# Two transformer blocks on one core: inversions of the first mixer in another order, parameters of the first norm turned late

## What was changed

At the start: a semaphore of its own for the unit matrix and one for the norm gains; a small transpose of the gains alone ahead of the first norm; all other parameters' transposes and the bias product go to the end of the first feed-forward; the input is loaded in two halves; four products of ones are run on TensorE at the start, and a square root of one column on ScalarE. In the mixer: the splits of the first output weights (units 26, 27 and out_split(2, 3)) move from ahead of the inversions and from level 1 to level 5 and behind the last level; the bonus comes after the scaling of ar; the convolution's taps go inside the levels, and each level's keep_products now stands ahead of the level's sums on VectorE; level 5 writes its first halves alone and the transposed ones follow in last_level; two of the four last copies go to ScalarE.

```diff
--- before.py
+++ after.py
@@ -122,6 +122,8 @@
         p_loaded = sem("p_loaded")
+        ident_loaded = sem("ident_loaded")
+        gains_loaded = sem("gains_loaded")
         p_loaded_pool = sem("p_loaded_pool")
@@ -184,6 +186,7 @@
         eps_set = []
+        ones_set = []
@@ -192,6 +195,13 @@
             eps_set.append(done("dve", dve.memset(eps[:, 1:2], LN_EPS / ALPHA ** 2)))
+            ones_set.append(done("dve", dve.memset(arena[:, 0:HALF], 1.0)))
+        @block.tensor
+        def _(pe):
+            pe.wait_ge(dve_done, ones_set[0])
+            for _ in range(4):
+                pe.matmul(bank[7][:, :], arena[:, 0:P], arena[:, 0:HALF], start=True, stop=True)
@@ -251,11 +261,6 @@
-        @block.scalar
-        def _(act):
-            act.dma_start(tab[0:32, :], a["rel_bias_2"]).then_inc(p_loaded, 16)
-            act.dma_start(onehot[:, :], a["c_onehot"]).then_inc(p_loaded, 16)
         consts = ((block_ones, "c_block_ones"), (level, "c_level"), (level0_t, "c_level0_t"), (upper, "c_upper"),
@@ -266,48 +271,65 @@
+        early = 5
         @block.scalar
         def _(act):
-            act.dma_start(ident[:, :], a["c_ident"]).then_inc(p_loaded, 16)
+            act.dma_start(ident[:, :], a["c_ident"]).then_inc(ident_loaded, 16)
             act.wait_ge(prow_zero, 1)
-            for tile, row, n, src, width in rows[0::2]:
+            tile, row, n, src, width = rows[0]
+            act.dma_start(prow[row:row + n, tile, 0:width], src).then_inc(gains_loaded, 16)
+            act.wait_ge(dve_done, eps_set[0])
+            act.activation(junk[:, :], eps[:, 0:1], ACT.Sqrt)
+            for tile, row, n, src, width in rows[1:early]:
                 act.dma_start(prow[row:row + n, tile, 0:width], src).then_inc(p_loaded, 16)
...
             pool.wait_ge(prow_zero, 1)
-            for tile, row, n, src, width in rows[1::2]:
+            for tile, row, n, src, width in rows[early:]:
                 pool.dma_start(prow[row:row + n, tile, 0:width], src).then_inc(p_loaded_pool, 16)
-        def parameter_columns():
+            pool.dma_start(tab[0:32, :], a["rel_bias_2"]).then_inc(p_loaded_pool, 16)
+            pool.dma_start(onehot[:, :], a["c_onehot"]).then_inc(p_loaded_pool, 16)
+        def gain_columns():
...
             def _(pe):
-                pe.wait_ge(p_loaded, 16 * (len(rows[0::2]) + 3))
-                pe.wait_ge(p_loaded_pool, 16 * len(rows[1::2]))
-                for tile in range(3):
-                    ins = pe.transpose(bank[0][:, tile * P:tile * P + P], prow[:, tile, :], ident[:, :])
-                ins.then_inc(pcol_in, 1)
-                pe.wait_ge(bias_in, 1)
-                pe.matmul(bank[1][0:16, 0:384], tab[:, :], onehot[:, :], start=True, stop=True).then_inc(bias_done, 1)
+                pe.wait_ge(ident_loaded, 16)
+                pe.wait_ge(gains_loaded, 16)
+                pe.transpose(bank[0][:, 0:48], prow[0:48, 0, :], ident[0:48, 0:48]).then_inc(pcol_in, 1)
...
                 dve.wait_ge(pcol_in, 1)
-                dve.tensor_copy(pcol[:, :, :], bank[0][:, 0:3 * P].rearrange("p (a b) -> p a b", a=3)
-                                ).then_inc(pcol_done, 1)
+                dve.tensor_copy(pcol[:, 0, 0:48], bank[0][:, 0:48]).then_inc(pcol_done, 1)
+        def parameter_products(pe):
+            pe.wait_ge(p_loaded, 16 * (early - 1))
+            pe.wait_ge(p_loaded_pool, 16 * (len(rows) - early + 2))
+            for tile in range(3):
+                ins = pe.transpose(bank[4][:, tile * P:tile * P + P], prow[:, tile, :], ident[:, :])
+            ins.then_inc(pcol_in, 1)
+            pe.wait_ge(bias_in, 1)
+            pe.matmul(bank[5][0:16, 0:384], tab[:, :], onehot[:, :], start=True, stop=True).then_inc(bias_done, 1)
+        def parameter_columns():
...
             def _(dve):
+                dve.wait_ge(pcol_in, 2)
+                dve.tensor_copy(pcol[:, 0, 48:P], bank[4][:, 48:P])
+                dve.tensor_copy(pcol[:, 1:3, :], bank[4][:, P:3 * P].rearrange("p (a b) -> p a b", a=2)).then_inc(pcol_done, 1)
                 dve.wait_ge(bias_done, 1)
-                dve.tensor_scalar(bias_row[:, :], bank[1][0:16, 0:384], 8.0, None, ALU.mult).then_inc(bias_done, 1)
+                dve.tensor_scalar(bias_row[:, :], bank[5][0:16, 0:384], 8.0, None, ALU.mult).then_inc(bias_done, 1)
...
             def _(pool):
-                pool.wait_ge(pcol_done, 1)
+                pool.wait_ge(a_used, 12)
                 for dst, name in consts:
@@ -319,19 +341,12 @@
-        x_loaded = sem("x_loaded")
+        x_loaded = [sem("x_loaded0"), sem("x_loaded1")]
...
         def _(sp):
-            sp.dma_start(x[:, :, :], a["x"][0].rearrange("(t p) d -> p t d", p=P)).then_inc(x_loaded, 16)
-        @block.scalar
-        def _(act):
-            act.wait_ge(x_loaded, 16)
-        @block.vector
-        def _(dve):
-            dve.wait_ge(x_loaded, 16)
+            for t in range(NT):
+                sp.dma_start(x[:, t, :], a["x"][0, t * P:t * P + P, :]).then_inc(x_loaded[t], 16)
@@ -590,7 +605,7 @@
             if base == 0:
-                parameter_columns()
+                gain_columns()
                 load_constants()
@@ -651,6 +666,8 @@
                 def _(act):
+                    if counts["xp"] == 0:
+                        act.wait_ge(x_loaded[t], 16)
                     for h in range(2):
@@ -675,7 +692,7 @@
                 def _(dve):
-                    dve.wait_ge(p_loaded, 16 * (len(rows[0::2]) + 3))
+                    dve.wait_ge(ident_loaded, 16)
             update_rows(0, 0)
@@ -977,6 +994,8 @@
                     down_rows(pe, 2, t, h)
+                if B0 == 0:
+                    parameter_products(pe)
                 down_ready(pe, i + 1, 1)
@@ -999,6 +1018,8 @@
                 last_downs(pe)
+            if B0 == 0:
+                parameter_columns()
             root_table()
@@ -1436,7 +1457,7 @@
             evacuate(9)
-            split(23, 24)
+            split(23, 24, 25)
@@ -1455,19 +1476,18 @@
             conv_input(1)
-            split(25, 26)
...
             def _(dve):
-                dve.wait_ge(pe_done, m["rkrsum"])
-                for i in range(2):
-                    m["bonus"] = done("dve", dve.tensor_tensor(bonus[:, 2 * i:2 * i + 2, :], two(2 + i), v[:, 2 * i:2 * i + 2, :],
-                                                               ALU.mult))
                 V(dve, dve.tensor_tensor(bt[:, :, :], bt[:, :, :], kk[:, :, :], ALU.mult))
...
                                                                    ALU.mult, ALU.mult))
+                dve.wait_ge(pe_done, m["rkrsum"])
+                for i in range(2):
+                    m["bonus"] = done("dve", dve.tensor_tensor(bonus[:, 2 * i:2 * i + 2, :], two(2 + i), v[:, 2 * i:2 * i + 2, :],
+                                                               ALU.mult))
                 dve.wait_ge(dve_done, m["ar"])
@@ -1485,9 +1505,6 @@
                 m["vtoks"] = done("act", act.activation(vtok[:, 1, :], bank[1][:, :], ACT.Copy))
-            split(27)
-            conv_taps(0)
-            conv_taps(1)
@@ -1504,6 +1521,7 @@
                         if c:
+                            pe.wait_ge(dve_done, m["bonus"])
                             pe.wait_ge(pt_read, R0 + 15)
@@ -1612,10 +1630,8 @@
                         else:
-                            dve.tensor_tensor(XP[0:64, g, 0, :, :], new[0:64, 0, :, :], XP[0:64, g, 0, :, :], ALU.add)
-                            for q in parts:
-                                m["x", g] = done("dve", dve.tensor_tensor(XT[q, g, :, q], new[q, 1, :, :], XP[q, g, 1, :, :],
-                                                                          ALU.add))
+                            m["low", g] = done("dve", dve.tensor_tensor(XP[0:64, g, 0, :, :], new[0:64, 0, :, :], XP[0:64, g, 0, :, :],
+                                                                        ALU.add))
@@ -1623,7 +1639,7 @@
                     for g in range(4):
-                        pe.wait_ge(dve_done, m["x", g])
+                        pe.wait_ge(dve_done, m["low", g])
                         if g >= 2:
@@ -1637,6 +1653,13 @@
+                @block.vector
+                def _(dve):
+                    for g in range(4):
+                        new = bank[2 + g][:, :].rearrange("p (n h c) -> p n h c", n=2, h=4)
+                        for q in (higher, lower):
+                            m["x", g] = done("dve", dve.tensor_tensor(XT[q, g, :, q], new[q, 1, :, :], XP[q, g, 1, :, :], ALU.add))
                 if filler:
@@ -1644,14 +1667,22 @@
                         pe.wait_ge(act_done, m["ys", g])
+                        pe.wait_ge(dve_done, m["x", g])
                         for h in range(4):
...
-                @block.vector
-                def _(dve):
-                    for g in range(4):
+                @block.scalar
+                def _(act):
+                    for g in (1, 3):
```

(50 more changed lines are left out.)

## The computation

```python
def _rmsnorm(x, gain, eps=NORM_EPS):
    xf = x.astype(jnp.float32)
    y = xf * lax.rsqrt(jnp.mean(xf * xf, axis=-1, keepdims=True) + eps)
    return (y * gain.astype(jnp.float32)).astype(x.dtype)

def _swiglu(h, w_gate, w_up, w_down):
    return (jax.nn.silu(h @ w_gate) * (h @ w_up)) @ w_down

def _conv_rwkv_mixer(h, w_in, conv_w, mu_shift, w0, w_up, a0, a_up, g_up,
                     k_k, k_a, r_k, ln_w, ln_b, w_out):
    p = h @ w_in
    ...
    gate_b, gate_c, h_in = jnp.split(p_conv, 3, axis=-1)
    y_conv = gate_b * _short_conv(gate_c * h_in, conv_w)
    ...
    # per step and head: S = S * w + (S a) b^T + v k^T;  y = S r
    y = _rwkv7_scan(r_h, decay_h, k_h, v_h, -kk, kk * a_h)
    y = (y - mu) * lax.rsqrt(var + RWKV_GN_EPS) * ln_w + ln_b
    y = y + jnp.sum(r_h * k_h * r_k, axis=-1, keepdims=True) * v_h      # the bonus
    y_rwkv = y.reshape(B, T, RWKV_WIDTH).astype(h.dtype) * g
    return jnp.concatenate([y_conv, y_rwkv], axis=-1) @ w_out

def first_block(x, ...):
    for layer in range(DEPTH):
        g = norm_gains[layer]
        x = x + 0.5 * _swiglu(_rmsnorm(x, g[0]), ffn_w_gate[layer, 0], ffn_w_up[layer, 0], ffn_w_down[layer, 0])
        h = _rmsnorm(x, g[1])
        x = x + mixer(h)
        x = x + 0.5 * _swiglu(_rmsnorm(x, g[2]), ffn_w_gate[layer, 1], ffn_w_up[layer, 1], ffn_w_down[layer, 1])
```

## The kernel as it stood

| | before |
|---|---|
| time, median of 3 (lowest to highest) | 2246.75 us (2246.24 to 2247.04) |
| profiled execution: its time, its span | 2241.44 us, 2239.5 us |
| PE busy, share of the span | 2139.8 us, 96% |
| DVE, ACT, POOL busy | 70%, 55%, 8% |
| chain that ended last | PE 86%, DVE 7%, ACT 5%, DMA 1% |

### Its profile

The page is one execution under the profiler, slowest core; times in us unless marked ns, Lnnn a source line. Parts: engine busy times, 40 slices in busy tenths (PEclk is TensorE's granted clock), DMA queues, the critical chain, the costliest instruction groups (busy, mean ns, idle before and its releaser), DMA issues.

```text
span 2239.5 us, 36935 instructions
## 1 busy us (share of the span) xinstructions
PE 2139.8 (96%) x13279; PEld 1823.1 (81%) x13279; DVE 1565.0 (70%) x2481; ACT 1224.4 (55%) x1736; POOL 187.7 (8%) x185
## 2 busy tenths in 40 slices
PE   7999988999999988999999998799999999999996
PEld 6888878888888876788888878578888888977885
DVE  6666683777677665577677665868779765778766
ACT  6555721655565556565465545955546554346552
POOL 1001041000000011000000001001002000521000
PEclk9999998999999998999999999999999999999998
DMA  7665530566576632487756635047656663536762
GB/s 225 194 182 138 142 96 1 166 191 191 147 202 192 177 97 66 133 246 209 219 171 194 190 100 174 1 150 216 195 170 188 197 183 108 161 126 184 213 181 75
DMA packets 474480, 358.06 MB, mean 160 GB/s; under 512 B 13660, under 2 KB 440056, under 8 KB 474392
## 3 DMA queue, kind: packets, MB, share of 16 engines
q1 hardware_dynamic: 470112, 344.83, 52.3%
q0 software_dynamic: 3808, 11.83, 1.7%
q10 hardware_dynamic: 472, 0.20, 0.0%
HBM read 355.73 MB, written 1.07 MB: 159 GB/s over the span
## 4 chain that ended last, share of the span: by engine, by line
PE 86%; DVE 7%; ACT 5%; issue 1%; DMA 1%; POOL 0%; DVEq 0%; ACTq 0%; POOLq 0%
PE bank L931 29%; PE bank L957 21%; PE bank L933 15%; PE bank L478 4%; PE bank L428 4%; DVE lo_a L351 2%; ACT arena L2735 1%; PE bank L3071 1%; PE bank L1161 1%; PE bank L3109 1%; PE bank L602 1%; PE bank L585 1%; DVE stat L738 1%; DVE x_res L560 1%; PE bank L2976 1%
## 5 line engine op out<-in xcount | busy, mean ns | idle before, releaser
L931 PE MATMUL bank<-act_split,hi_a 128*128 128x512 f32 x2816 | 1001.8, 398 | 3.4 <-DVE act_split L637 3.4
L933 PE MATMUL bank<-act_split,lo_a 128*128 128x256 f32 x2816 | 789.9, 280 | 0.0
L351 DVE TENSOR_TENSOR lo_a<-raw_a,hi_a 128x1024 fp32r<-128x1024 f32 x484 | 582.9, 1243 | 132.4 <-ACT hi_a L345 128.5
L931 PEld LDWEIGHTS bank<-act_split,hi_a 128*128 128x128 f32 x2816 | 529.0, 188 | 133.9 <-issue 5.0
L345 ACT ACTIVATE hi_a<-raw_a 128x1024 fp32r<-128x1024 f32 x484 | 495.6, 1055 | 115.3 <-PE bank L933 57.1
L933 PEld LDWEIGHTS bank<-act_split,lo_a 128*128 128x128 f32 x2816 | 531.6, 189 | 7.0 <-issue 0.7
L899 DVE TENSOR_REDUCE hf<-bank 128x256 f32<-128x512 f32 x176 | 121.5, 690 | 311.2 <-PE bank L933 311.2
L868 ACT ACTIVATE hi_b<-raw_b 128x1024 fp32r<-128x1024 f32 x176 | 186.4, 1059 | 197.4 <-PE bank L957 197.4
L957 PE MATMUL bank<-hi_b,h_hi 128*128 128x512 f32 x704 | 276.6, 393 | 0.5
L957 PE MATMUL bank<-lo_b,h_hi 128*128 128x512 f32 x704 | 275.9, 392 | 0.0
L957 PE MATMUL bank<-hi_b,h_lo 128*128 128x512 f32 x704 | 274.0, 389 | 0.0
(11 more groups left out here) (468 smaller groups left out, 2490.4 us busy)
## 6 DMA issues: line engine op xcount, KB each, us to landing
raw_a<-in_ffn_w_gate SPq DMA_DIRECT2D x176, 512.0 KB, 5.2
raw_a<-in_ffn_w_up SPq DMA_DIRECT2D x176, 512.0 KB, 6.2
raw_b<-in_ffn_w_down SPq DMA_DIRECT2D x176, 512.0 KB, 3.5
raw_a<-in_hgrn_w_in SPq DMA_DIRECT2D x32, 512.0 KB, 4.7
raw_a<-in_even_w_in SPq DMA_DIRECT2D x24, 512.0 KB, 4.3
raw_a<-in_nsa_w_in SPq DMA_DIRECT2D x16, 512.0 KB, 4.6
raw_a<-in_even_w_out SPq DMA_DIRECT2D x8, 512.0 KB, 4.1
raw_a<-in_odd_w_out SPq DMA_DIRECT2D x8, 512.0 KB, 4.1
```

The source lines that it names most:

```text
L351: dve.tensor_tensor(lo_a[:, slot, :], raw_a[:, slot, :], hi_a[:, slot, :].bitcast(F32), ALU.subtract).then_inc(a_lo_done, 1)
L931: pe.matmul(parts[:, :].rearrange("p (m t) -> p m t", m=2), hi_a[:, n % 4, w], act_split[:, :, k, :], start=(k == 0), stop=False)
L933: return pe.matmul(parts[:, 0:T], lo_a[:, n % 4, w], act_hi[:, k, :], start=False, stop=(k == KC - 1))
```

## Measured

Change in run time: -1.2%.

| | before | after |
|---|---|---|
| time, median (lowest to highest) | 2246.89 us (2246.24 to 2247.30) | 2216.53 us (2216.07 to 2220.28) |
| ratio, with its 95% interval | | 0.9881 (0.9863 to 0.9899) |
| profiled execution: its time, its span | 2241.44 us, 2239.5 us | 2216.07 us, 2214.0 us |

The change makes the kernel 1.2% faster. The ratio stands for 22.7 to 30.8 us; the two profiled executions differ by 25.5 us in span, the two medians by 30.4 us.

The account below looks back on a forecast made before the run. TensorE, 96% busy over the span, was taken to starve in two stretches, the start and the first mixer. 2246.75 - 4.5 (start) - 19 (mixer) = 2223 us, range 2213 to 2234.

Parts of the forecast that it names:

- The start: Kernel start: first product near 15.5 us, 6.5 us earlier; less late parameter work, net gain 4.5 us.
- the late parameter work: End of first feed-forward: parameter transposes (0.87 us) and bias product (about 1.4 us) come back onto TensorE.
- The first masked copies of the matrices: First mixer, at 307.24 us before: with splits and taps moved, the matrices should start about 4 us earlier.
- Level 2 forecast 9 us earlier and level 4 10 us: First mixer's inversions: level 2 ends 9 us earlier, level 4 about 10 us earlier than 344.41 us.
- The moved splits of the output weights: First mixer: two splits at 318.35 us (3.37 us) hold level 2's products; moving them frees the levels.
- The last stretch: Level 4's end to corrected rows' first product: 28 us becomes 16 us, as four pieces release the last level, not twelve.
- The clock of 0.63: Granted clock for much of the 28 us between level 4's end and the corrected rows' first product.
- A loss of 3 us in the chunk outputs: Behind the last level: moved splits (about 5 us of VectorE, 4 of ScalarE) cost perhaps 3 us.
- The other side: Inversions: TensorE at 1.2 GHz for all 70 us, late splits starve outputs; some 30 us back, 2254 us; slower 0.03.

## Looking back

### Why the prediction was right, and where two of its terms missed

**The main cause.** The inversion of the mixer's triangular matrices runs in five levels and a last one. In the kernel before, VectorE had twelve pieces of level 5's sums, the convolution's low half and two masked copies to do before TensorE could go on to the last level: its next product, one for the outputs, waited for the masked copies. TensorE idled from 353.4 to 358.0 us, and the granted clock then stood at 0.50 (1.2 GHz) from 357.8 to 374 us, through the small products of the last level and what follows it. The change lets the last level start after four pieces of sums, puts the masked copies ahead of the sums and the low half behind; TensorE is busy 7.41 of 7.50 us from 341.0 to 348.5 us and the clock stays at full level. From the end of level 4's sums to the second chunk's first product it took 34.1 us before and takes 20.9 us now, 13.2 of the mixer's 20.2 us. Putting only level 5 back into its old form cost the mixer 9.9 us. Leaving every wait of the old order in place and filling the idle stretch with four products that nobody reads gave 7.2 us from level 5's first sum to the second chunk (8.1 us over the mixer). So about half of the mixer's gain is one wait behind level 5, and most of what that wait cost was the slow clock after it. The Trainium skill, "TensorE: Matmul & The Clock Gate", section "Part 1: The HAM clock gate", states that a clock gate passes all pulses or half of them, set by how busy the array has recently been. It also states that the same kernel can meet this gate in different phases from run to run. The traces agree: the long stretches stand at a granted clock of 1.00 or 0.50, with values between only in windows around a change, and the same old mixer took 204.2 and 209.5 us in two traces.

**Direction and size: right.** Forecast were 23.5 us, to 2223 us, of which 4.5 us at the start and 19 us in the mixer; measured were 2216.5 us, 30.4 us less by the medians, 26.7 us (22.7 to 30.8) by the ratio, 25.5 us by the two traces. Behind the mixer the two traces run alike, 1822 us each.

**The start, 4.5 us forecast, 5.1 us measured: right in the sum, with errors that cancel.** The forecast took the products' start 6.5 us earlier and charged 2.3 us for the late parameter work; that gives 4.2 us, which was written as 4.5. The first weight product was put at 15.5 us and came at 14.45 us. The late parameter work was priced by what it took at the start; at the end of the feed-forward it took 1.07 us (0.33 and 0.74). Not foreseen was that TensorE idles from 11.1 to 14.45 us, and runs its next 3.85 us at a granted clock of 0.56, which by estimate takes back about 1.7 us ((1 - 0.56) x 3.85). With the start's part alone the kernel reached the mixer 4.5 us earlier and was 4.7 us faster (0.9 to 8.5).

**The first masked copies of the matrices, forecast 4 us earlier: right.** Counted from the mixer's first product, they start 4.0 us earlier (9.12 less 5.08).

**Level 2 forecast 9 us earlier and level 4 10 us: this step failed.** Their sums end 6.2 and 6.9 us earlier, counted from the mixer's first product. The 4 us of the masked copies were passed on whole by the forecast; in the trace only 1.2 us reach the end of level 1's sums. VectorE itself used up the rest: two of the convolution's taps, which had stood ahead of the masked copies, and one more pair of copies now stand behind them and ahead of level 1's sums. From the first masked copy to the end of these sums VectorE was busy 7.8 of 11.2 us before and is busy 13.3 of 14.1 us now. The taps also take longer in their new place. Here are two operations of the first tap, before and then after, each with a window (stretch, length, busy us of TensorE, of its weight loads, of VectorE, ScalarE and GpSimd, the granted clock, DMA share, GB/s).

```profile
304.28 1.00 DVE L1387 SCALAR_TENSOR_TENSOR arena<-arena,pcol 128x256 f32<-128x256 f32 x2
304.00:306.00 2.00, 1.50 (x74) 1.36 (x66) 1.66 (x5) 0.46 (x2) 0.10 (x1) 1.00 0.52 176
```

```profile
302.92 1.70 DVE L1408 SCALAR_TENSOR_TENSOR arena<-arena,pcol 128x256 f32<-128x256 f32 x2
302.00:304.00 2.00, 1.17 (x18) 1.01 (x20) 1.93 (x4) 0.78 (x3) 2.00 (x4) 1.00 0.00 0
```

Beside an idle GpSimd they take 1.00 us, beside a busy one 1.70 us. The old kernel shows both as well: 1.01 us at 323.18 us, when GpSimd had just ended its masks, and 1.70 us at 331.21 us, beside them. The two taps took 2.8 us of VectorE before and take 5.0 us now; of three taps up to level 2, 4.4 and 7.6 us. That about equals what is missing at level 2, but no run parts it from the rest, so its share is not shown.

GpSimd's own memset of the product tiles (2.66 us from 298.03 us) waits for the bonus, which now stands behind the scaling, and the first level mask comes only 0.7 us earlier than before. This did not decide: with the bonus alone moved back the mask came 1.3 us earlier, and yet the sums of level 1, those of level 4 and the end of the mixer all came 1.6 us later, because the scaling came later and the masked copies with it (92.3 us behind the mixer's first product, not 90.2 us). The moved splits of the output weights, to which the forecast gave much of these levels, were worth 2.1 us by the end of level 4, shown by putting them back. Part of the 6.9 us may not be the order's at all: the kernel before with four products added behind level 5 has the same instructions up to there and ended level 4's sums 2.1 us sooner than before, at a granted clock of 1.00 from 302 to 342 us, where before had windows of 0.50 to 0.88 between 308 and 328 us.

**The last stretch, 28 us to 16 us forecast: right, for both its reasons.** From the end of level 4's sums to the first product with the whole inverse passed 27.9 us, and now 15.1 us. The prediction named the granted clock and the pieces ahead of the last level but did not part them; the runs put some 7 to 8 us on the clock. The clock of 0.63 that it read was the mean of a window from 360 to 380 us: 0.50 up to 374 us, full from 376 us on.

**A loss of 3 us in the chunk outputs forecast: this step failed.** ScalarE's three late splits do take 2.94 us of the chain and TensorE waits 0.6 us for them, but from the first product with the whole inverse to the second chunk's first product pass 5.8 us against 6.2 us, since the old order ran part of this at half clock. At full clock it takes 5.0 us with the old order (the kernel before with four products added) and 5.0 us in the new one with the splits at their old places, so the late splits cost 0.6 to 0.8 us, not 3. This error and the one on the levels cancel, which is luck: 19 us were forecast for the mixer, and 20.2 us measured.

**The other side.** A slow clock over the whole of the inversions was named as the way to a slower kernel. It did not come: in the changed kernel the granted clock falls near the start of the first feed-forward (0.56) and near 300 us (0.78 and 0.58), and stands at 1.00 in every window from 310 us to the mixer's end.

**Open.** The levels' order of taps and copies, the copies on ScalarE and the low half's move were not run apart from each other. Between them they hold what is left of the 20.2 us behind 9.9 (level 5's old form), 1.4 (splits) and 1.6 (bonus), about 7 us if such pieces add at all, and some 2 us of this may be the clock's in the one trace of before, as said of the levels. The parts of the start (gains first, input in halves, the products of ones, the early square root) were not run apart either. The medians differ by 5 us more than the profiled executions; all the timed executions of before in that comparison were longer than the profiled one (2241.44 us) by 4.8 us or more, and none of them has a trace.

### What to carry to other kernels

In a chain of small dependent products, price a wait of TensorE with what may follow it: here a wait of 3.3 us and one of 4.6 us each cost 7 to 8 us more through the clock (the first by estimate), while one of 2.9 us was followed by the half clock in two traces and by the full clock in a third, so look at the granted clock behind each wait and not only at the wait. On the engine that feeds the chain, put first what the next product needs (four pieces, not twelve) and behind it what nobody waits for yet. When work is moved ahead of something else, ask what now stands between it and the goal: the masked copies came 4 us earlier, but the taps that had made room for them stood ahead of the next sums, beside a busy GpSimd, and some 3 of the 4 us did not arrive. The third engine that was held up, GpSimd with its memset, looked like the reason and was not.

### What the runs showed of the hardware

- The granted clock fell to 0.50 behind idle stretches of 4.6 us (before) and 3.3 us (level 5 put back), and stayed there for 16 us in which TensorE was busy nearly all the time (16.03 of 16.20 us before) with small products. With the 4.6 us filled but for 0.93 us it did not fall there.
- Ahead of level 2 TensorE waits 2.85 or 2.86 us in three traces of the old order; behind it the clock fell to 0.50 and 0.52 in two (the kernel before, the start alone) and stayed at 1.00 in the third (four products added further on).
- The same instructions at the same place meet it differently: the old mixer took 204.2 us in one trace and 209.5 us in another, with 23 us at 0.50 instead of 16 behind the same wait of 4.6 us.
- Two SCALAR_TENSOR_TENSOR of 128x256 on VectorE take 1.00 us while GpSimd is idle and 1.70 us while it runs TENSOR_TENSOR on tiles of 128x256, in the old and the new kernel alike.
- Three products of 128x128 and one of 33x384 on TensorE take 1.07 us of the chain inside a busy stretch, against 2.26 us at the start.
